# Attention: TensorE issues the values of an older unit ahead of the transposes of a younger one

### What is the reference?

```python
s = jnp.einsum('brcqhd,brckhd->brchqk', qb, kw).astype(jnp.float32) * (Dh ** -0.5)
s = s + jnp.transpose(bias, (2, 0, 1))
s = jnp.where(valid, s, NEG_INF)
m = jnp.max(s, axis=-1, keepdims=True)
e = jnp.exp(s - m)
den = jnp.sum(e, axis=-1)
o = jnp.einsum('brchqk,brckhd->brcqhd', e, vw.astype(jnp.float32))
```

### Which lines change?

In step n TensorE now issues score(n), then weigh(n-4), then turn(n-3). Nothing else is changed: the units, the waits of each function, the buffers and the order on the other engines stay.

```diff
@@ -1631,10 +1631,10 @@
             for n in range(U + RING + 1):
                 if n < U:
                     score(n)
+                if 0 <= n - RING - 1 < U:
+                    weigh(n - RING - 1)
                 if 0 <= n - RING < U:
                     turn(n - RING)
-                if 0 <= n - RING - 1 < U:
-                    weigh(n - RING - 1)
```

### Where does the old version spend its time?

One profiled execution on the slowest core, in us unless ns is written; L12 is line 12 of the kernel. 1 busy time (PEld: TensorE's weight loads), 2 busy tenths in 40 slices (PEclk: granted clock), 3 DMA queues, 4 the chain that ended last, 5 costly groups with the idle time before them and its releaser, 6 DMA issues. The chain is left out here.

```text
span 695.8 us, 10952 instructions; the slowest of 8 cores (688.3 to 695.8 us)
## 1 busy us (share of the span) xinstructions
PE 641.7 (92%) x4067; PEld 542.4 (78%) x4067; DVE 478.3 (69%) x1085; ACT 335.2 (48%) x645; POOL 16.8 (2%) x22
## 2 busy tenths in 40 slices
PE   4999999998999999998999749969999999999993
PEld 4887888887887777877856327769999999999772
DVE  4899975978944986277632857768878777976323
ACT  5773313334353422234534865538566556654332
POOL 1000300000000000101000000000000000000000
PEclk9999999999999999999999658989999999999997
DMA  7853253513475233755704639527555565551001
GB/s 196 269 166 90 68 170 126 166 53 113 132 198 143 62 101 82 209 142 138 233 4 74 216 63 301 192 67 252 212 217 222 223 218 222 194 194 56 1 0 61
DMA packets 49739, 101.70 MB, mean 146 GB/s; under 512 B 16343, under 2 KB 23063, under 8 KB 46534
## 3 DMA queue, kind: packets, MB, share of 16 engines
q1 hardware_dynamic: 49686, 101.00, 46.2%
HBM read 92.03 MB, written 10.76 MB: 148 GB/s over the span
## 5 line engine op out<-in xcount | busy, mean ns | idle before, releaser
L92 PE MATMUL ffn_bank<-tail_x_hi,tail_up_hi 128*128 128x258 f32 x352 | 100.5, 286 | 1.4 <-PEq L63 1.4
L94 PE MATMUL ffn_bank<-tail_x_hi,tail_up_lo 128*128 128x258 f32 x352 | 100.3, 285 | 0.0
L93 PE MATMUL ffn_bank<-tail_x_lo,tail_up_hi 128*128 128x258 f32 x352 | 100.0, 284 | 0.0
L967 ACT CAST proj_x_hi<-proj_x_raw 128x512 fp32r<-128x512 f32 (+1 forms) x72 | 43.5, 606 | 104.9 <-DMA proj_x_raw<-in_x_by_residue 53.2
L1109 DVE TENSOR_TENSOR proj_x_lo<-proj_x_raw,proj_x_hi 128x512 fp32r<-128x512 f32 (+1 forms) x72 | 48.5, 674 | 55.8 <-ACT proj_x_hi L967 42.2
L92 PE MATMUL proj_bank<-proj_x_hi,proj_w_hi 128*128 128x512 f32 (+1 forms) x160 | 62.3, 389 | 9.2 <-DVE proj_x_lo L1109 9.2
L2128 DVE TENSOR_TENSOR tail_up_lo<-tail_up_lo_raw,tail_up_hi 128x2048 fp32r<-128x2048 f32 x22 | 50.4, 2290 | 28.9 <-ACT tail_up_hi L2124 28.9
L92 PEld LDWEIGHTS ffn_bank<-tail_x_hi,tail_up_hi 128*128 128x128 f32 x352 | 67.7, 192 | 2.3 <-issue 1.6
L93 PEld LDWEIGHTS ffn_bank<-tail_x_lo,tail_up_hi 128*128 128x128 f32 x352 | 67.9, 193 | 0.7
L94 PEld LDWEIGHTS ffn_bank<-tail_x_hi,tail_up_lo 128*128 128x128 f32 x352 | 67.4, 192 | 0.0
L94 PE MATMUL proj_bank<-proj_x_hi,proj_w_lo 128*128 128x512 f32 (+1 forms) x160 | 59.5, 372 | 0.0
(11 more groups left out here) (368 smaller groups left out, 1495.9 us busy)
## 6 DMA issues: line engine op xcount, KB each, us to landing
tail_up_lo_raw<-in_ffn_w_up SPq DMA_DIRECT2D x22, 1024.0 KB, 6.7
ffn_down_lo_raw<-in_ffn_w_down SPq DMA_DIRECT2D x22, 512.0 KB, 3.5
proj_x_raw<-in_x_by_residue SPq DMA_DIRECT2D x32, 256.0 KB, 2.9
proj_x_raw<-in_x_by_token SPq DMA_DIRECT2D x32, 256.0 KB, 3.0
proj_w_raw<-in_w_in SPq DMA_DIRECT2D x24, 256.0 KB, 4.0
value_rows<-proj_v_rows SPq DMA_DIRECT2D x16, 256.0 KB, 5.1
att_v_far<-value_rows SPq DMA_DIRECT2D x1, 4096.0 KB
whole_w_out<-in_w_out SPq DMA_DIRECT2D x8, 512.0 KB, 9.6
```

Of the source, the lines that this page charges most:

```text
L92: pe.matmul(out, left[0], right[0], start=first, stop=False)
L93: pe.matmul(out, left[0], right[1], start=False, stop=False)
L94: return pe.matmul(out, left[1], right[0], start=False, stop=last)
L967: nc.scalar.copy(x_hi[:, slot, 0:width], x_raw[:, slot, 0:width]).then_inc(x_hi_ready, 1)
```

### What were the times without the change?

| | before |
|---|---|
| device time, median of 3 runs | 700.53 us (698.04 to 740.72) |
| the profiled execution: own time, span of its slowest core | 697.56 us, 695.8 us |
| spans of the 8 cores in it | 688.3 to 695.8 us |
| TensorE matmul busy over the span | 641.7 us (92%) |
| VectorE, ScalarE busy over the span | 478.3 us (69%), 335.2 us (48%) |
| attention units, on the profiled core | about 322 to 405 us from the start |

### What was expected?

The prediction took TensorE's own issue as the limit in near and mid units, VectorE in far units. Near 8 us plus mid 1.5, taken down to about 8 on 700.5, gave 708.5 us, range 701 to 717.

### Did it help?

Change in run time: +1.0%.

The kernel after the change takes 707.17 us (median of 4 runs, 704.82 to 722.43); the kernel before, with one execution more beside it, takes 699.28 us (697.74 to 740.72). The ratio is 1.010 with a 95% interval of 1.0051 to 1.015: about 8 us slower, within 2%.

What follows compares the result with a forecast made beforehand.

Steps and rivals of the forecast that it cites:

- The loop as mechanism: Near units: weigh(n-4) ahead of turn(n-3) closes a loop of turn, copy_turned, weigh, next turn; the copy hides only behind the next score.
- The length of the loop: Near unit: turn 0.54 us, VectorE's copy 0.42, weigh 0.44, two handovers of 0.05 each; 1.50 us against 0.99.
- The term of the near units: Near units: 0.5 us lost in each of 16 units, 8 us, all on the path.
- The mid units: Mid units: score of 0.84 us outlasts copy with handovers, 0.52; at most 0.1 us lost per unit, 1 to 2 us in 16.
- The halo and far units: Halo scores are longer still; in far units VectorE is the limit, 2.85 of 3 us busy, so TensorE's order matters little.
- The other side, slower by over 2% through the clock: Near units: gaps lower TensorE's clock; at half speed 0.9 us more per unit, about 14 us more, 723 us; chance 0.16.
- The total: Whole kernel: 8 + 1.5 us, taken a little lower, about 8 us on 700.5; 708.5 us expected.
- that deduction: Whole sum: 8 + 1.5 taken a little lower, to about 8 us, for near-stage work that the gaps absorb.

### Why was the prediction right, and where it was off?

The forecast was 708.5 us (701 to 717) with a loss of about 8 us; measured were 707.17 against 699.28, a loss of 7.9 us, ratio 1.010 (1.0051 to 1.015). The main cause is a closed loop between TensorE and VectorE. TensorE transposes a unit's exponential (turn), VectorE copies the result out of PSUM (the copy), and TensorE multiplies that copy with the values (weigh). With weigh of unit n-4 ahead of turn of unit n-3, TensorE can't start the next transposes before VectorE has copied the last ones out. A step of the near and mid units then lasts turn 0.49 + copy 0.42 + weigh 0.44 + handovers 0.10 = 1.45 us, where TensorE's own issue needs 0.99 (near) and 1.35 (mid). The 16 near units went from 14.5 to 19.7 us and the 16 mid units from 22.3 to 23.8, together 6.7 of the 7.9 us.

**The loop as mechanism: right.** The prediction said that the copy would be left with only the next score to hide behind, and that turn, copy, weigh and next turn would close into a loop. With weigh still ahead of turn, but issued for the unit five behind instead of four, near units fell back to 14.1 us (19.8 after, 14.5 before) and mid units to 22.1 (23.8 after, 22.3 before). A second copy on VectorE between turn and weigh cost 0.0 us in 16 mid units in the old order and 4.0 us in the new one. With the change in near and mid units alone, near took 19.7 and mid 23.9 us, and the cores at full clock 7.4 us more in the mean.

**The length of the loop: 1.50 us forecast, 1.44 to 1.45 measured.** The forecast added turn 0.54, copy 0.42, weigh 0.44 and two handovers. Turn was taken with 0.54 us, as it stood behind the score's matmuls in the old order; in the loop it takes 0.49. The handovers, estimated at 0.05 each, measured 0.04 and 0.06.

**The term of the near units: mis-sized, 8 us forecast, 5.2 us measured.** This is the step of the sum that was off. It multiplied 0.5 us by 16 units. In the first four of the 16 steps there is no weigh to issue, so no loop: on core 0 these four take 0.32, 0.33, 0.70 and 0.71 us from bias_and_max (VectorE's step on the score) to bias_and_max, the same before and after. The other 12 give 12 x 0.45 = 5.4 us. In a software pipeline the steps that pay are those in which both ends of the wait are in work.

**The mid units: right,** 1 to 2 us forecast, 1.5 us measured (22.3 to 23.8). The reason given fell short: if it were enough that the score (0.84 us) outlasts the copy with its handovers (0.52), nothing would wait, and yet weigh's weight loads stood idle 0.48 us for the copy in the steady mid step. The mid units run on the same loop, 1.44 us; little is lost because TensorE's own 1.35 us of issue is only 0.09 short of it, and 16 x 0.09 = 1.4 us. The forecast's 0.1 per unit came from no sum of that loop, so its closeness is in part luck.

**The halo and far units: right in the main.** The prediction put them at nothing. The change from the halo units on alone moved the time by 0.1% (712.31 against 711.41 us), on a chip where half the cores ran at a lower clock; 1 or 2 us are not excluded. In the full change halo units took 0.1 to 0.3 us more, and far units 0.5 us more as the median of the differences core by core (from 0.8 less to 3.7 more).

**The other side, slower by over 2% through the clock: did not happen.** The prediction gave a chance of 0.16 to a way in which the new gaps lower TensorE's clock. In the new steady near steps TensorE was busy 2.63 of 3 us, and the granted clock was 1.00, the 2.4 GHz level. The rival took its fear from a far stretch with TensorE busy 1.78 of 3 us and a clock of 0.56; another far stretch of the kernel before, 2.67 of 5 us busy, stood at 1.00 (core 0, 380 to 385 us). On core 7 after the change the clock was at 0.50, 1.2 GHz, from 322 to 328 us, and its near units took 22.9 us, 3.1 more than the 19.8 of others. But on cores 2, 5 and 7 the clock had fallen 1.3 us or more before the first weigh of a near unit (on core 7 between 319.7 and 320.5 us, with that weigh at 321.38), and up to there both kernels issue the same instructions. So the change did not set the fall off on these cores. Nor does the idle stretch ahead of the units alone: TensorE was busy 0.80 of 3 us there on core 7, and 0.79 of 3 on core 0, whose clock stayed at 1.00. What sets it off stays open, and also whether the change made it last longer on core 7 (to 330 us) than on cores 2 and 5 (3.3 to 3.6 us, and 0.9 us of near time each).

**The total: closer than its terms, by luck.** The prediction added 8 and 1.5, and took 1.5 off again for work that the gaps would absorb, which no row showed: the 12 closed near steps alone come to 5.4 us, and 5.2 were measured, so there was almost nothing absorbed. Measured, the near and mid terms give 5.2 + 1.5, with halo and far 0.1 + 0.5: 7.3 us, and single cores add to it: 3.8 us of waiting for a weight transfer on core 2, the slowest of the profiled execution. The part of the kernel behind the attention, which the change does not touch, also came out 1.8 us longer in the mean of the profiled cores, for no reason that the runs show. So what was too much in one term was made up by that deduction and by small terms that were not in the sum. Whether the change brings that longer wait was not tried; waits of the same kind stand in kernels with the old order too, 0.9 to 1.3 us in the kernel before and up to 2.8 us with the old order and a second copy.

### What carries over to other kernels?

In a software pipeline over several engines, count for each handover what the waiting engine issues between the two ends. Swapping two operations within a step removes no work, but it can take a unit of distance out of one handover; if the younger unit's first half then stands behind the older one's second half, the round trip over the other engine becomes the step. To price it, add up the loop along both engines, compare it with the issue time of the fuller engine, and multiply the excess by the steps in which the loop is closed, not by all units; work added to the link is a cheap test, as it is free while the loop is open.

### What did the runs show of the hardware?

In the new order with a second copy in the mid units, two copies of 96x256 from PSUM on VectorE, recorded with 0.42 and 0.41 us, started 0.34 us apart (346.22 and 346.56), and the second added 0.33 us to the step: a duration in the trace is more than the price of a further instruction of the kind. After the change near and mid steps ran at 1.45 and 1.44 us though the score's matmuls take 0.49 and 0.84.

A gap that repeats in each step need not mean too few buffers. The Trainium skill, page "Perfetto Trace Analysis", section "Optimization Strategy", says that consistent bubbles, the same gap repeating on the engine that should be saturated, can mean that there is not enough SBUF or PSUM for the next tile. In this trace the gap of 0.48 us in TensorE's weight loads ahead of weigh repeats in the steady near and mid steps with the same buffers as before, and it goes when weigh is issued a unit later: here it is the order of issue. In the far units of that same experiment the page's reading may hold: there weigh waits for one of two PSUM banks, 4.0 us in 9 waits; a third bank was not tried.
